# Rows of w_mod two tiles at a time, and up to twelve tiles summed by one product

**Trace summary.** The page is one execution under the profiler, slowest core; times in us unless marked ns, Lnnn a source line. Parts: engine busy times, 40 slices in busy tenths (PEclk is TensorE's granted clock), DMA queues, the critical chain, the costliest instruction groups (busy, mean ns, idle before and its releaser), DMA issues.

```text
span 724.4 us, 15516 instructions; the slowest of 8 cores (720.2 to 724.4 us)
## 1 busy us (share of the span) xinstructions
PE 674.6 (93%) x5410; PEld 646.4 (89%) x5410; DVE 382.9 (53%) x857; ACT 266.8 (37%) x596; POOL 1.5 (0%) x11
## 2 busy tenths in 40 slices
PE   2699799999999999999999999998999699999995
PEld 1478699999999999999999999998998699999995
DVE  0466667657647667565554532246343677664423
ACT  4544543534443533443343312215322344323212
POOL 0000000000000000000000000000000000000000
PEclk9899899999999999999999999999999899999998
DMA  8975040221312212121322793433234143976671
GB/s 216 322 241 185 5 142 30 94 83 59 117 60 88 89 59 89 59 88 60 117 88 86 223 320 109 165 117 117 88 118 146 34 168 102 255 232 210 197 231 30
DMA packets 26619, 94.93 MB, mean 131 GB/s; under 512 B 2864, under 2 KB 4528, under 8 KB 26416
## 3 DMA queue, kind: packets, MB, share of 16 engines
q1 hardware_dynamic: 26400, 91.31, 38.9%
q10 hardware_dynamic: 144, 2.63, 1.2%
HBM read 93.40 MB, written 0.52 MB: 130 GB/s over the span
## 4 chain that ended last, share of the span: by engine, by line
PE 79%; DVE 7%; DMA 5%; issue 4%; ACT 3%; SPq 1%; DVEq 0%; ACTq 0%
PE pp L1507 17%; PE pp L1509 16%; PE pp L1508 16%; PE pp L1517 11%; DMA mid<-wt 5%; PE pS L1650 3%; PE pM L1545 2%; PE pS L1636 2%; PE pS L1637 2%; PE pp L1661 1%; PE pp L1662 1%; PE pM L1556 1%; PE pp L1591 1%; PE pS L1545 1%; PE pp L1596 1%
## 5 line engine op out<-in xcount | busy, mean ns | idle before, releaser
L1507 PE MATMUL pp<-hS,ws 128*128 128x256 f32 (+2 forms) x768 | 242.5, 316 | 8.4 <-DVE ws L1125 5.4
L1509 PE MATMUL pp<-hS,ws 128*128 128x256 f32 (+2 forms) x768 | 238.7, 311 | 0.0
L1508 PE MATMUL pp<-hS,ws 128*128 128x256 f32 (+2 forms) x768 | 238.2, 310 | 0.0
L1507 PEld LDWEIGHTS pp<-hS,ws 128*128 128x128 f32 x768 | 145.6, 190 | 14.3 <-issue 14.3
L1508 PEld LDWEIGHTS pp<-hS,ws 128*128 128x128 f32 x768 | 146.3, 190 | 0.0
L1509 PEld LDWEIGHTS pp<-hS,ws 128*128 128x128 f32 x768 | 146.0, 190 | 0.0
L1125 DVE TENSOR_TENSOR ws<-raw,ws 128x1024 fp32r<-128x1024 f32 x49 | 59.8, 1221 | 12.3 <-ACT ws L825 12.2
L825 ACT ACTIVATE ws<-raw 128x1024 fp32r<-128x1024 f32 x49 | 51.6, 1054 | 29.6 <-PE pp L1509 29.4
L996 ACT ACTIVATE tg<-pp 128x384 f32<-128x384 f32 (+2 forms) x48 | 18.3, 383 | 101.1 <-PE pp L1509 74.9
L1423 DVE TENSOR_TENSOR pt<-pS,pt 128x512 fp32r<-128x512 f32 (+1 forms) x56 | 31.4, 609 | 20.9 <-ACT pt L1050 20.9
L1507 PE MATMUL pp<-yS,ws 128*128 128x384 f32 (+1 forms) x128 | 40.4, 316 | 0.0
(11 more groups left out here) (202 smaller groups left out, 1032.4 us busy)
## 6 DMA issues: line engine op xcount, KB each, us to landing
raw<-wt SPq DMA_DIRECT2D x99, 512.0 KB, 4.4
mid<-wt SPq DMA_DIRECT2D x34, 512.0 KB, 6.0
more<-wt SPq DMA_DIRECT2D x27, 512.0 KB, 5.5
xs<-xs_in SPq DMA_DIRECT2D x4, 642.0 KB, 10.6
x<-xs_in ACTq DMA_DIRECT2D x1, 2568.0 KB, 16.2
early<-wt SPq DMA_DIRECT2D x4, 512.0 KB, 15.2
xo<-xo_in SPq DMA_DIRECT2D x4, 254.0 KB, 11.6
out<-h_own SPq DMA_DIRECT2D x2, 256.0 KB, 2.5
```

Source lines behind the costliest of these rows:

```text
L1507: pe.matmul(o, hi, a[:, 0, k, c], start=first, stop=False)
L1508: pe.matmul(o, hi, a[:, 1, k, c], start=False, stop=False)
L1509: last = pe.matmul(o, lo, a[:, 0, k, c], start=False, stop=end)
```

**Old kernel.**

| | before |
|---|---|
| median of 3 runs | 725.96 us (725.44 to 741.41) |
| profiled execution: its own time | 726.0 us |
| span of its slowest core | 724.4 us (cores 720.2 to 724.4) |
| granted TensorE clock, mean of each core | 0.976 to 0.989 |
| PE busy | 674.6 us, 93% |
| DVE busy | 382.9 us, 53% |
| ACT busy | 266.8 us, 37% |

**Reference program.**

```python
for l in range(DEPTH):
    mod_x = jnp.einsum('bd,de->be', jax.nn.silu(c), w_mod[l]) + b_mod[l]
    shift_x, scale_x, gate_x = jnp.split(mod_x[:, None, :], 3, axis=-1)
    mod_c = jnp.einsum('d,de->e', jax.nn.silu(c_ctx), w_mod[l]) + b_mod[l]
    shift_c, scale_c, gate_c = jnp.split(mod_c, 3, axis=-1)
    hx = rms_norm(x, norm_w[l]) * (1.0 + scale_x) + shift_x
    hc = rms_norm(ctx, norm_w[l]) * (1.0 + scale_c) + shift_c
    px = project(hx, w_in[l])
    pc = project(hc, w_in[l])
    ...
    x = x + gate_x * out_x
```

**Change tried.** A row item now stands for both tiles of a pair. The stationary side is a window of a wider `silu_p`, in which the two vectors lie at columns 22 and 23 among zeros; a window that begins 2n columns earlier puts tile n's rows at partitions 2n and 2n+1 of each group of 32, and all tiles of a group accumulate into the same 128 columns of PSUM. One copy and one product with a wider 0/1 matrix serve a whole group: one pair for the eight early ones, four pairs for the gate of layer 0, six pairs twice for layer 1. `modulate` collects credit and lays a pair when it has two. The result of an early pair lies in four neighbouring columns of `pM`.

```diff
-V_ALL = V_SEL + 2
+LATE = 6
+V_ALL = V_SEL + 4 * LATE
...
+SHIFTS = 4 * LATE - 2
...
 class Pair:
 
 
-    def __init__(self, n, layer, tiles):
-        self.n, self.layer, self.tiles = n, layer, tiles
-        self.rows_after = self.sum_after = 0
+    def __init__(self, n, tiles, group):
+        self.n, self.tiles, self.group = n, tiles, group
+        self.place = 2 * len(group.pairs)
+        group.pairs.append(self)
+        self.rows_after = 0
+
+
+class Group:
+
+
+    def __init__(self, n, size):
+        self.n, self.size, self.pairs = n, size, []
+        self.sum_after = 0
+
+    def tiles(self):
+        return [t for pair in self.pairs for t in pair.tiles]
 
     def early(self):
         return self.n < KT
+
+    def last(self):
+        return self.pairs[-1]
 
 
...
-            rows = []
+            credit = [0]
             if layer == 0:
-                firsts = [(0, 2 * KT + 2 * i) for i in range(KT // 2)] + [(1, 2 * i) for i in range(3 * KT // 2)]
+                firsts = [(0, 2 * KT + 2 * i, KT // 2) for i in range(KT // 2)]
+                firsts += [(1, 2 * i, LATE) for i in range(3 * KT // 2)]
...
             def modulate(n=1):
 
-                for _ in range(n):
-                    if not rows and firsts:
-                        at, i = firsts.pop(0)
-                        pair = self.pair(at, i, i + 1)
-                        rows.extend([("row", pair, 0), ("row", pair, 1)])
-                    if rows:
-                        if len(due) and rows[0][2] == 0:
-                            it.append(("modsum", due.pop(0)))
-                            if it[-1][1].n == KT + KT // 2 - 1:
-                                it.append(("modv", 0, 2 * KT, 3 * KT))
-                                continue
-                        it.append(rows.pop(0))
-                        if it[-1][2]:
-                            due.append(it[-1][1])
+                credit[0] += n
+                while firsts and credit[0] >= 2:
+                    credit[0] -= 2
+                    if due:
+                        it.append(("modsum", due.pop()))
+                        if it[-1][1].tiles()[-1].layer == 0:
+                            it.append(("modv", 0, 2 * KT, 3 * KT))
+                    at, i, size = firsts.pop(0)
+                    pair = self.pair(at, i, i + 1, size)
+                    it.append(("row", pair))
+                    if len(pair.group.pairs) == size:
+                        due.append(pair.group)
...
                 early = [self.pair(0, j, KT + j) for j in range(KT)]
 
                 def rows_at(j):
-                    return [("row", early[j], 0), ("row", early[j], 1)] if j < KT else []
+                    return [("row", early[j])] if j < KT else []
 
                 def summed(j):
-                    return [("modsum", early[j]), ("modk", j), ("norm0", j)] if j < KT else []
+                    return [("modsum", early[j].group), ("modk", j), ("norm0", j)] if j < KT else []
...
-        silu_t, silu_p = sb("silu_t", [P, 2 * KT]), sb("silu_p", [P, KT, ROWS])
-        rows_s = sb("rows_s", [P, 2 * P])
+        silu_t, silu_p = sb("silu_t", [P, 2 * KT]), sb("silu_p", [P, KT, SHIFTS + ROWS])
+        rows_s = sb("rows_s", [P, P])
...
-        def rows_of(pair):
-
-            return pS[:, 2 * BANK:2 * BANK + 2 * P] if pair.early() else pM[:, P:3 * P]
+        def rows_of(group):
+
+            return pS[:, 2 * BANK:2 * BANK + P] if group.early() else pM[:, P:2 * P]
...
-                    pair, e = item[1:]
-                    if e:
+                    pair, group = item[1], item[1].group
+                    if pair is group.last():
                         act.wait_ge(row_done, pair.tiles[1].mod + 1)
-                        wait(act, mod_done, pair.n)
-                        act.activation(rows_s[:], rows_of(pair), ACT.Copy).then_inc(rows_kept, 1)
+                        wait(act, mod_done, group.n)
+                        act.activation(rows_s[:], rows_of(group), ACT.Copy).then_inc(rows_kept, 1)
...
-                    t = pair.tiles[e]
-                    wait_raw(pe, t)
-                    wait(pe, rows_kept, pair.n)
-                    if not pair.early():
+                    pair, group = item[1], item[1].group
+                    wait(pe, rows_kept, group.n)
+                    if not group.early():
                         wait(pe, modv_ready, pair.rows_after)
-                    for k in range(KT):
-                        g = k % GROUPS
-                        last = pe.matmul(rows_of(pair)[g * ROWS:(g + 1) * ROWS, e * P:(e + 1) * P], silu_p[:, k, :],
-                                         raw_tile(t)[:, k * P:(k + 1) * P], start=(k < GROUPS),
-                                         stop=(k >= KT - GROUPS))
-                    last.then_inc(row_done, 1)
+                    for e, t in enumerate(pair.tiles):
+                        wait_raw(pe, t)
+                        at = SHIFTS - 2 * (pair.place + e)
+                        for k in range(KT):
+                            g = k % GROUPS
+                            last = pe.matmul(rows_of(group)[g * ROWS:(g + 1) * ROWS], silu_p[:, k, at:at + ROWS],
+                                             raw_tile(t)[:, k * P:(k + 1) * P],
+                                             start=(k < GROUPS and pair.place + e == 0),
+                                             stop=(k >= KT - GROUPS and t is group.tiles()[-1]),
+                                             skip_group_check=True)
+                        last.then_inc(row_done, 1)
                 elif kind == "modsum":
 
-                    pair = item[1]
-                    pe.wait_ge(rows_kept, pair.n + 1)
-                    wait(pe, modv_ready, pair.sum_after)
-                    for e, t in enumerate(pair.tiles):
-                        at = 2 * (t.layer * 3 * KT + t.i)
-                        last = pe.matmul(pM[:, at:at + 2], rows_s[:, e * P:(e + 1) * P], vec[:, V_SEL:V_SEL + 2],
-                                         start=True, stop=True)
-                    last.then_inc(mod_done, 1)
+                    group = item[1]
+                    tiles = group.tiles()
+                    pe.wait_ge(rows_kept, group.n + 1)
+                    wait(pe, modv_ready, group.sum_after)
+                    at = 4 * group.n if group.early() else 2 * (tiles[0].layer * 3 * KT + tiles[0].i)
+                    pe.matmul(pM[:, at:at + 2 * len(tiles)], rows_s[:], vec[:, V_SEL:V_SEL + 2 * len(tiles)],
+                              start=True, stop=True).then_inc(mod_done, 1)
...
-    return np.float32(np.arange(P)[:, None] % ROWS == np.arange(2)[None, :])
+    return np.float32(np.arange(P)[:, None] % ROWS == np.arange(4 * LATE)[None, :])
```

More of the change, by code:

```diff
@@ L142, in __init__ @@
     def __init__(self):
-        self.items, self.tiles, self.pairs, self.steps = [], [], [], []
+        self.items, self.tiles, self.pairs, self.groups, self.steps = [], [], [], [], []
         self.mods = self.sums = self.rounds = 0
@@ L151, in new_tile, with pair @@
         return t
-    def pair(self, layer, a, b):
-        pair = Pair(len(self.pairs), layer, [self.new_tile("mod", layer, a), self.new_tile("mod", layer, b)])
+    def pair(self, layer, a, b, size=1):
+        if not self.groups or len(self.groups[-1].pairs) == self.groups[-1].size:
+            self.groups.append(Group(len(self.groups), size))
+        tiles = [self.new_tile("mod", layer, a), self.new_tile("mod", layer, b)]
+        pair = Pair(len(self.pairs), tiles, self.groups[-1])
         self.pairs.append(pair)
@@ L342, in build @@
             if layer == 0:
-                modulate(2 * len(firsts) + len(rows))
+                modulate(2 * len(firsts))
         it.append(("final",))
@@ L354, in number @@
             if item[0] == "row":
-                t = item[1].tiles[item[2]]
-                t.mod, self.mods = self.mods, self.mods + 1
-                t.begins = t.ends = n
+                for t in item[1].tiles:
+                    t.mod, self.mods = self.mods, self.mods + 1
+                    t.begins = t.ends = n
                 item[1].rows_after = len(self.mods_before)
@@ L425, in number @@
             t.raw = n
-        self.tables_after = max(t.raw for pair in self.pairs if pair.early() for t in pair.tiles)
-        early = {t.raw for pair in self.pairs if pair.early() for t in pair.tiles}
+        self.tables_after = max(t.raw for group in self.groups if group.early() for t in group.tiles())
+        early = {t.raw for group in self.groups if group.early() for t in group.tiles()}
         last_split = [[t for t in self.split if t.ws() == w][-1] for w in range(WS)]
@@ L920, in _ @@
                     act.wait_ge(half_bias, 2)
-                    act.activation(modv[:, 0, k, :], pM[:, 2 * k:2 * k + 2], ACT.Identity,
+                    act.activation(modv[:, 0, k, :], pM[:, 4 * k:4 * k + 2], ACT.Identity,
```

(15 more changed lines are left out.)

**After the run.** New time over old: 0.9884, so faster.

| | before | changed |
|---|---|---|
| median of 4 runs | 727.11 us | 717.54 us |
| ratio, 95% interval | | 0.9884 [0.9864, 0.9904] |
| profiled execution: its own time | 726.0 us | 717.1 us |
| spans of its cores | 720.2 to 724.4 us | 711.8 to 715.3 us |
| PE instructions | 5,410 | 5,336 |

The kernel became 1.2% faster, 8.4 us by the ratio (0.0116 x 727).

The account below looks back on a forecast made before the run. The prediction took TensorE, busy 93% of the span, to bound the kernel where the change acts. Its terms, 6.2 - 1.2 + 4 + 1 = 10 us, gave 716 us, a gain of 1.4%, range 710.5 to 723.

Parts of the forecast that it names:

- TensorE's queue bounds the kernel: Where the change acts, TensorE is busy 93% of the span and heads the chain; time taken from its queue is kernel time.
- The late sums: In TensorE's queue, 16 late sums of 0.43 us become three of about 0.22 us, saving 6.2 us.
- the gap: Late rows without a sum start 0.09 us late, giving back 13 x 0.09 = 1.2 us.
- Sixteen fewer visits: Changes between 128-wide and 32-wide work around row tiles: sixteen fewer at 0.25 us save 4 us.
- Eight early sums: Each early sum halves from 0.58 us at most, 2 us together; 1 counted, since that stage also waits for DMA.
- Nothing is added: Products over w_mod stay, 48 tiles of 16 instructions; the sum is only 6.2 - 1.2 + 4 + 1 = 10 us.
- its one rival: Late pairs or split tiles wait half a DMA landing: 35 us on top, about 751 us; unlikely, slower by over 2% 0.06.

**Why the prediction held, and what it missed.**

The forecast was 716 us, a gain of 10 us; measured were 717.54 us and a gain of 8.4 us, 1.2% (ratio 0.9884, 0.9864 to 0.9904). That it came so close is in part luck: two gains were priced 1.3 us too low each, the visits and the early sums, and two new waits that it did not see, 1.75 and 0.8 us, took back the same 2.6 us.

*TensorE's queue bounds the kernel, so what is taken out of it is time.* Right, and this is the main cause: the change takes 13 of 16 late sums, and 16 of 32 late visits (blocks of row products laid between other work), out of a queue that is busy 93% of the span. With the grouped sums alone the kernel was 7.8 us faster, with the paired rows alone 2.9 us. In a stretch of 185.3 us, in which only one core of the kernel before ever waits, the two save 2.65 and 3.47 us, and both together 6.0.

*The late sums, 5.0 us net of the gap.* Right. A sum of four instructions adds 0.34 us, one of two 0.14 us, for up to twelve tiles: 16 x 0.34 - 3 x 0.14 = 5.0. An instruction with 24 columns is followed by the next after 0.115 us (0.23 / 2), one with 2 columns after 0.108 (0.43 / 4). The Trainium skill (TensorEngine Tiling (Array Packing), Instruction Overhead) says that a matmul of one column takes as long as one of 60, and the trace agrees to 7 ns for 2 against 24.

*Sixteen fewer visits, each a change to the 32-wide shape and back, at 0.25 us, 4 us.* The mechanism was right, the term too small: a lone tile costs 0.76 us of the queue and a pair 1.21, so a visit saved is worth 0.31, and 0.33 by the stretch; 16 of them are 5.3 us. What had been counted too low is the overlap between the two tiles of a pair: a lone tile holds the next start back by 0.57 us, two in one block by 1.01 instead of 1.14, 0.13 saved where the forecast had 0.06.

*Eight early sums, 1 us counted of 2, since that stage also waits for DMA.* Too careful in the trace: the stretch of the early pairs (30 to 68 us of the kernel before, measured between the same instructions) fell from 36.9 to 34.6 us, and went back to 36.9 with the early pairs alone restored. Each early sum is waited for by the norm behind it, so half of its products and 0.1 us of copy (0.36 to 0.26 us) count there. In the total it is not proved: with the early pairs restored the kernel took 718.0 us, the same as changed, while three of its cores fell to half clock at the end of the attention and seven of the changed one. The kernel with the grouped sums alone speaks for it: it gained 7.8 us (6.6 to 8.9 by its interval), of which the late sums explain 5.0.

*Nothing is added.* This is the step that failed. The sum of the prediction has only removals and a returned gap, and its one rival looked at DMA, while no late row of the changed kernel waited for a weight tile. But the rewritten `modulate` dropped the `continue` that left a turn empty behind the gate's sum. Now a pair of rows follows at once, must wait until VectorE has read that bank, and VectorE has work on `pt` to do first: 1.75 us of idle TensorE on every core, and half clock for 3.4 us behind it on three, which cost these 1.5 us. With that pair laid one turn later and nothing else changed the kernel took 713.26 us, 1.9% faster than before (ratio 0.9811). By one trace of each kernel, 1.8 us of what it gained on the changed kernel lie at the gate's sum, and 2.8, less 1.2 given back further on, at the end of layer 0's attention (494 to 559 us of the kernel before), where no core fell to half clock any more. A second, small wait is new too: where a lone row used to lie in the attention, TensorE now stands 0.8 us for `pt`; it is in every kernel with paired rows and in none with single ones.

With the measured sizes the removals less the small wait are 5.0 + 5.3 + 2.3 - 0.8 = 11.8 us, and less the gate's wait 10.0. The changed kernel gained 8.4 us (7.0 to 9.9 by its interval); of the 1.6 us between, half clock behind that wait, which the sum leaves out, can explain 1.5 on three of the cores. The kernel without the gate's wait gained 13.7 us (11.9 to 15.5); the excess over 11.8 is of the size of what it saves at the end of the attention, 0.5 us of waiting and, against the six cores of the kernel before that fell to half clock there, 1.5 us.

**What to carry to other kernels.**

Where one engine's queue is full, price small work by start to start, from the last product before it to the first one back in step behind it: the change of shape (0.3 us a visit here) can cost as much as the product. When sparse work is packed, look for the empty turns in the old order and ask what each of them hid; here putting one such turn back gained 4.3 us, about half as much as the whole change, though only 1.8 us of it at the turn itself.

A change of one or two microseconds can't be read from the total of a kernel in which short waits flip the clock. Compare stretches between the same instructions.

**What the runs showed of the hardware.**

Whether a wait of TensorE is followed by half clock changed from kernel to kernel with almost the same wait. At the end of layer 0's attention the wait for VectorE's `hS` is 1.5 to 2.0 us; behind it six of eight cores fell to half clock in the kernel before, seven in the changed one, all eight with single rows and grouped sums (1.9 us), two with paired rows alone (2.0 us), three with the early pairs restored (2.0 us), and none with the later pair (1.5 us). Behind the gate's wait three of eight fell in the changed kernel (1.75 to 1.85 us), one with the early pairs restored (1.76 us) and none with paired rows alone (1.54 us). Such a fall lasted 3.4 or 6.8 us and cost 1.5 or 2.7 us (at the end of the attention of the changed kernel the stretch 494-516 takes 20.6 us without it, 22.1 and 23.3 with it). What decides it was not found.

A tile of 16 instructions of 128 x 32 weights and 128 columns adds 0.45 us to a visit, 28 ns an instruction, where a 128 x 128 product of 256 columns is followed by the next after 120 ns; at that pace 128 columns would take 60 ns, so instructions of different column groups must run beside each other here. Of the 0.76 us that a lone tile costs, the other 0.31 is the way in and out.
